# Row maxima of the later attention blocks masked on VectorE instead of TensorE, with some work reordered around them

### What is the reference?

```python
for l in range(DEPTH):                       # DEPTH = 2
    mod = silu(c) @ ada_w[l] + ada_b[l]
    sh1, sc1, g1, sh2, sc2, g2 = split(mod, 6)
    h = rms_norm(x, norm1_g[l]) * (1 + sc1) + sh1
    x = x + g1 * token_mixer(h)              # [8 attention heads x 64 | 4 mLSTM heads x 128] @ w_out
    h = rms_norm(x, norm2_g[l]) * (1 + sc2) + sh2
    x = x + g2 * conv_ffn(h)                 # (silu(conv(h @ up_a)) * (h @ up_v)) @ down
return rms_norm(x, final_g)

# in token_mixer: attention has a compressed, a selected and a window branch, 2 key groups
s_s, s_w = masked scores of the selected and of the window branch
p = exp(s - max over allowed keys); o = p @ v / sum(p)
mq, mk = split(silu(causal_dwconv(m_qk)), 2) # mLSTM queries and keys
```

### Which lines change?

Heads 16 to 31 of a layer no longer have the mask product; VectorE adds a mask `kmask` and takes the maximum in one instruction, and GpSimd builds that mask once per layer. The maxima of heads 15 and later, the convolution taps, the SiLUs, the gate scans and the sums of squares move to other steps. GpSimd makes a low part in one instruction of up to 2048 columns instead of four, except for one unit, and two of them now stand ahead of the first hidden low part. One `ada_turns` of layer 0 moves from ahead of the output projection's last unit to the middle of it.

```diff
@@ -98,8 +98,8 @@
 MAXES = [(b, h) for b in range(NBLK) for h in range(R)]
 WHOLE = 16
 NE = WHOLE + 2 * (len(MAXES) - WHOLE)
-MAX_A = {0: 16, 1: 17, 2: 18, 3: 19, 4: 20, 5: 22, 6: 23, 7: 24, 8: 26, 9: 27, 10: 28, 11: 29, 12: 30, 13: 31}
-MAX_B = {4: 21, 7: 25}
+MAX_A = {0: 15, 2: 18, 3: 19, 4: 20, 6: 23, 7: 24, 9: 27, 10: 28, 12: 30, 13: 31}
+MAX_B = {0: 16, 1: 17, 4: 21, 5: 22, 7: 25, 8: 26, 11: 29}
 W_OFF = [0, 512, 896, 1152]
 W_ALL = 1280
 
@@ -264,7 +264,10 @@
         den = att.place("den", [P, 2, 2])
         ssq = att.place("ssq", [P, TT, NH + MH])
         ssq2 = att.place("ssq2", [P, TT, NH + MH])
+        mask_at = aligned(att.at)
         sqj = att.place("sqj", [P, MD])
+        kmask = place("kmask", [P, T], at=mask_at)
+        assert mask_at + 4 * T <= union
 
         ffn = Region(ada_at, union)
         fy = ffn.place("fy", [P, 2, T])
@@ -320,6 +323,7 @@
         s_gat = sem("s_gat")
         s_S, s_nm, s_ST, s_exp, s_PV = (sem(n) for n in ("s_S", "s_nm", "s_ST", "s_exp", "s_PV"))
         s_nr, s_nrow = sem("s_nr"), sem("s_nrow")
+        s_mask = sem("s_mask")
         s_qm, s_cut = sem("s_qm"), sem("s_cut")
         s_gated, s_comb, s_asq = sem("s_gated"), sem("s_comb"), sem("s_asq")
         s_mS, s_mW, s_mWS = sem("s_mS"), sem("s_mW"), sem("s_mWS")
@@ -343,7 +347,7 @@
             return bank[2 * i], bank[2 * i + 1]
 
 
-        CONV_AT = {2: (MH, 2), 4: (MH, 1), 6: (MH, 0), 7: (MH + 2, 2), 9: (MH + 2, 1), 10: (MH + 2, 0)}
+        CONV_AT = {2: (MH, 2), 4: (MH, 1), 6: (MH, 0), 9: (MH + 2, 2), 10: (MH + 2, 1), 16: (MH + 2, 0)}
         C_BANK = (6, 7, 4, 5)
 
         def max_events(m):
@@ -591,17 +595,16 @@
             pool.drain().then_inc(s_const, 1)
             pool.drain().then_inc(s_flo, CREDIT)
 
+            def low(l, u):
+
+                pool.wait_ge(s_hi, l * UNITS + u + 1)
+                g.tensor_tensor(w_lo[:, slot_of(l, u), :], w_raw[:, slot_of(l, u), :],
+                                w_hi[:, u % HI, :].bitcast(F32), ALU.subtract).then_inc(s_lo, 1)
+
             def low_part(l, u, n):
                 pool.wait_ge(s_hi, l * UNITS + u + 1)
-                for i in range(4):
-                    cols = slice(i * n // 4, (i + 1) * n // 4)
-                    last = g.tensor_tensor(w_lo[:, slot_of(l, u), cols], w_raw[:, slot_of(l, u), cols],
-                                           w_hi[:, u % HI, cols].bitcast(F32), ALU.subtract)
-                last.then_inc(s_lo, 1)
-
-            def low(l, u):
-
-                low_part(l, u, SLOT)
+                g.tensor_tensor(w_lo[:, slot_of(l, u), 0:n], w_raw[:, slot_of(l, u), 0:n],
+                                w_hi[:, u % HI, 0:n].bitcast(F32), ALU.subtract).then_inc(s_lo, 1)
 
             def square(first, norm, c8):
 
@@ -649,6 +652,12 @@
                 g.memset(v_m[:, :, :, MD:MD + 1], 1.0)
                 pool.drain().then_inc(s_vone, 1)
                 for u in range(2, 15):
+                    if u == 12:
+                        pool.wait_ge(s_aused, AIN if l == 0 else 2 * AUNITS)
+                        g.memset(kmask[:], 0.0)
+                        pool.drain()
+                        g.affine_select(out=kmask[:, T - P:], in_=kmask[:, T - P:], compare_op=ALU.is_ge, fill=NEG,
+                                        base=0, pattern=[[-1, P]], channel_multiplier=1).then_inc(s_mask, 1)
                     if u in (4, 5):
                         low_part(l, u, 4 * 288)
                     else:
@@ -734,7 +743,14 @@
                 for q in range(3):
                     if q == 2:
                         pool.wait_ge(s_ws, 3 * l + 1)
-                    low(l, 16 + q)
+                        pool.wait_ge(s_hi, l * UNITS + U_UP + 1)
+                        for i in range(4):
+                            cols = slice(i * SLOT // 4, (i + 1) * SLOT // 4)
+                            last = g.tensor_tensor(w_lo[:, slot_of(l, U_UP), cols], w_raw[:, slot_of(l, U_UP), cols],
+                                                   w_hi[:, U_UP % HI, cols].bitcast(F32), ALU.subtract)
+                        last.then_inc(s_lo, 1)
+                    else:
+                        low(l, 16 + q)
                     for c8 in (2 * q, 2 * q + 1):
                         squared(c8)
                 squared(KD - 2)
@@ -745,13 +761,15 @@
                     g.tensor_tensor(hid_lo[:, f, :], ft[:, f % 2, :], hid_hi[:, f, :].bitcast(F32), ALU.subtract)\
                         .then_inc(s_flo, 1)
 
+                low(l, U_UP + 2)
+                low(l, U_UP + 3)
                 for f in range(KF):
-                    if f + 2 + U_UP < U_DOWN:
-                        low(l, U_UP + 2 + f)
-                    else:
+                    if f + 2 + U_UP >= U_DOWN:
                         d = f + 2 + U_UP - U_DOWN
                         k0, k1 = DOWN_K[d % 3]
                         low_part(l, U_DOWN + d, (k1 - k0) * 256)
+                    elif f > 1:
+                        low(l, U_UP + 2 + f)
                     hidden_low(l, f)
                 for q in range(4):
                     for d in range(3 * q + 2, min(3 * q + 5, UNITS - U_DOWN)):
@@ -990,8 +1008,8 @@
                         s.activation(tiny[:], eps[:], ACT.Exp)
 
                 for z, (b, kb) in enumerate(STEPS):
-                    if z == 13:
-                        for c8 in range(2, 2 * MH):
+                    if z in (10, 17):
+                        for c8 in range(2, MH + 2) if z == 10 else range(MH + 2, 2 * MH):
                             conv_silu(c8)
                     if z == 15:
                         high(l, U_OUT + 1)
@@ -1606,6 +1624,10 @@
                     dve.drain()
                     v.tensor_tensor(ib, ib, brow, ALU.subtract)
                     dve.drain()
+
+                def gate_rows():
+
+                    one = ones[0:MH, 0:1].broadcast_to([MH, T])
                     v.tensor_tensor_scan(fb, one, ib, -3.0e38, ALU.mult, ALU.max)
                     dve.drain()
                     v.tensor_tensor(mrow, brow, fb, ALU.add)
@@ -1623,13 +1645,17 @@
                     for i, e in enumerate(max_events(m)):
                         dve.wait_ge(s_S, l * NE + e + 1)
                         if m < WHOLE:
-                            out, src = nmx[:, b, 2 * h:2 * h + 2], bank[6 + e % 2][:, 0:2 * n]\
-                                .rearrange("p (b n) -> p b n", b=2)
+                            src = bank[6 + e % 2][:, 0:2 * n].rearrange("p (b n) -> p b n", b=2)
+                            v.tensor_reduce(out=nmx[:, b, 2 * h:2 * h + 2], in_=src, axis=AX.X, op=ALU.max,
+                                            negate=True).then_inc(s_nm, 1)
                         else:
-                            out, src = nmx[:, b, 2 * h + i:2 * h + i + 1], bank[6 + e % 2][:, 0:n]
-                        v.tensor_reduce(out=out, in_=src, axis=AX.X, op=ALU.max, negate=True).then_inc(s_nm, 1)
-
-                for m in range(WHOLE):
+                            src = bank[6 + e % 2][:, 0:n]
+                            v.tensor_tensor_reduce(out=src, in0=src, in1=kmask[:, T - n:T], scale=-1.0,
+                                                   scalar=3.0e38, op0=ALU.add, op1=ALU.min,
+                                                   accum_out=nmx[:, b, 2 * h + i:2 * h + i + 1]).then_inc(s_nm, 1)
+
+                dve.wait_ge(s_mask, l + 1)
+                for m in range(WHOLE - 1):
                     maxima(m)
 
                 def gated(b):
@@ -1673,10 +1699,13 @@
                         maxima(MAX_B[z])
                     if z in CONV_AT:
                         conv_tap(*CONV_AT[z])
-                    if z == 13:
+                    if z == 12:
                         gate_scan()
-                    if z == LAST[b] and b >= 1:
-                        squares(b - 1)
+                    if z == 14:
+                        gate_rows()
+                    if z - 1 in LAST[1:]:
+                        squares(LAST.index(z - 1) - 1)
+                squares(NBLK - 2)
 
                 def mixer_low(c8):
                     dve.wait_ge(s_mhi, l * KD + c8 + 1)
@@ -1980,6 +2009,8 @@
 
                 for e in range(2):
                     for kk in range(nk):
+                        if n == 1 and e == 1 and kk == 0:
+                            ada_turns(AOUT // 2 - 1)
                         if n == 2 * L and e == 1 and kk == nk - 3:
                             sum_squares(n, (0,))
                         if n == 2 * L and e == 1 and kk == nk - 1:
@@ -2132,8 +2163,7 @@
                                      start=False, stop=True)
                         else:
                             ps = bank[6 + e % 2]
-                            m(ps[:, 0:keys], q, qk[:, J_K + 2 * i + gr, 0:keys], start=True, stop=False)
-                            last = m(ps[:, t * P:keys], identb[:], tri[:], start=False, stop=True)
```

(8 more changed lines are left out.)

### What does the profiler show before the change?

The page is one execution under the profiler, slowest core; times in us unless marked ns, Lnnn a source line. Parts: engine busy times, 40 slices in busy tenths (PEclk is TensorE's granted clock), DMA queues, the critical chain, the costliest instruction groups (busy, mean ns, idle before and its releaser), DMA issues.

```text
span 1422.1 us, 17779 instructions
## 1 busy us (share of the span) xinstructions
PE 1387.6 (98%) x6913; PEld 1150.9 (81%) x6913; DVE 659.5 (46%) x1135; ACT 539.1 (38%) x740; POOL 711.0 (50%) x639
## 2 busy tenths in 40 slices
PE   5999999998999999999999999999999999999998
PEld 5888878887878888888888888787887888888886
DVE  5855357589554445543154455675463122111111
ACT  5413363663533333321142235455454333332112
POOL 3554235345365555546654533525356556555562
PEclk8999999999999999999999999999999999999999
DMA  9832120133276666564342312000133333323231
GB/s 363 282 106 90 60 89 1 60 113 125 61 236 192 191 194 193 174 206 161 112 142 69 119 61 89 30 1 1 60 90 89 89 107 101 89 90 107 85 105 59
DMA packets 181993, 163.21 MB, mean 115 GB/s; under 512 B 16053, under 2 KB 147605, under 8 KB 181909
## 3 DMA queue, kind: packets, MB, share of 16 engines
q1 hardware_dynamic: 180720, 161.83, 35.7%
q10 hardware_dynamic: 1189, 0.25, 0.1%
HBM read 159.96 MB, written 2.10 MB: 114 GB/s over the span
## 4 chain that ended last, share of the span: by engine, by line
PE 78%; issue 7%; POOL 4%; DVE 4%; ACT 3%; POOLq 2%; DMA 1%; DVEq 1%; SPq 0%; ACTq 0%
PE psum L1883 19%; PE psum L1885 19%; PE psum L1884 19%; PE psum L1931 5%; PE psum L1932 4%; PE psum L1934 3%; POOL w_lo L598 2%; PE psum L2282 1%; ACT w_hi L819 1%; POOLq L679 1%; PE psum L1942 1%; DVE psum L1320 1%; PE psum L2048 1%; POOLq L680 1%; POOL mixt L677 1%
## 5 line engine op out<-in xcount | busy, mean ns | idle before, releaser
L598 POOL TENSOR_TENSOR w_lo<-w_raw,w_hi 128x512 fp32r<-128x512 f32 (+2 forms) x412 | 510.4, 1270 | 514.7 <-ACT w_hi L819 514.6
L819 ACT ACTIVATE w_hi<-w_raw 128x2048 fp32r<-128x2048 f32 (+2 forms) x103 | 190.9, 1854 | 522.4 <-PE psum L1885 413.9
L1883 PE MATMUL psum<-h_hi,w_hi 128*128 128x512 f32 x896 | 355.5, 397 | 2.8 <-POOL w_lo L598 2.8
L1885 PE MATMUL psum<-h_hi,w_lo 128*128 128x512 f32 x896 | 349.8, 390 | 0.0
L1884 PE MATMUL psum<-h_lo,w_hi 128*128 128x512 f32 x896 | 349.5, 390 | 0.0
L1883 PEld LDWEIGHTS psum<-h_hi,w_hi 128*128 128x128 f32 x896 | 169.0, 189 | 37.2 <-POOL w_lo L598 3.8
L1885 PEld LDWEIGHTS psum<-h_hi,w_lo 128*128 128x128 f32 x896 | 168.6, 188 | 35.8
L1884 PEld LDWEIGHTS psum<-h_lo,w_hi 128*128 128x128 f32 x896 | 169.0, 189 | 33.2
L1883 PE MATMUL psum<-hid_hi,w_hi 128*128 128x512 f32 x384 | 150.9, 393 | 0.0
L1885 PE MATMUL psum<-hid_hi,w_lo 128*128 128x512 f32 x384 | 150.2, 391 | 0.0
L1884 PE MATMUL psum<-hid_lo,w_hi 128*128 128x512 f32 x384 | 150.0, 391 | 0.0
(11 more groups left out here) (322 smaller groups left out, 1862.7 us busy)
## 6 DMA issues: line engine op xcount, KB each, us to landing
w_raw<-in_ffn_up SPq DMA_DIRECT2D x88, 512.0 KB, 4.9
a_raw<-in_ada_w SPq DMA_DIRECT2D x56, 512.0 KB, 4.7
w_raw<-in_w_in SPq DMA_DIRECT2D x48, 512.0 KB, 4.4
w_raw<-in_ffn_down SPq DMA_DIRECT2D x32, 512.0 KB, 4.5
w_raw<-in_w_out SPq DMA_DIRECT2D x16, 512.0 KB, 4.3
a_raw<-in_ada_w SPq DMA_DIRECT2D x7, 1024.0 KB, 5.5
w_raw<-in_ffn_down SPq DMA_DIRECT2D x16, 384.0 KB, 3.0
a_mqk<-in_ada_w SPq DMA_DIRECT2D x4, 1024.0 KB, 9.6
```

The costliest lines, as they stand in the source:

```text
L598: last = g.tensor_tensor(w_lo[:, slot_of(l, u), cols], w_raw[:, slot_of(l, u), cols], w_hi[:, u % HI, cols].bitcast(F32), ALU.subtract)
L819: s.activation(w_hi[:, u % HI, 0:n], w_raw[:, r, 0:n], ACT.Copy).then_inc(s_hi, 1)
L1883: m(ps, l_hi, r_hi, start=first, stop=False)
L1885: return m(ps, l_lo, r_hi, start=False, stop=last)
```

### How fast was the old version?

| | |
|---|---|
| time, median of 3 | 1422.33 us (1421.31 to 1424.4) |
| time of the profiled execution | 1423.83 us |
| its span in the profile | 1422.1 us |
| TensorE (PE) busy | 1387.6 us, 98% |
| VectorE (DVE) busy | 659.5 us, 46% |
| ScalarE (ACT) busy | 539.1 us, 38% |
| GpSimd (POOL) busy | 711.0 us, 50% |
| chain that ended last | PE 78%, issue 7%, POOL 4%, DVE 4%, ACT 3% |
| TensorE's waits for a unit's low part | 2.8 us at L1883, 1.6 us at L1931 |

### Faster or slower?

The kernel needs nearly the same time, 0.22% more.

The changed kernel takes 1424.45 us (median of 20 runs, 1420.71 to 1433.64) where the kernel before takes 1422.83 us (20 runs, 1420.54 to 1424.4). The ratio is 1.0022, with a 95% interval of 1.0012 to 1.0033: slower by 0.2%, where 1413.5 us, 0.6% less, was forecast. Where they differ can be read nevertheless.

The account below looks back on a forecast made before the run. TensorE was taken to bound the kernel nearly everywhere, busy for 98% of the span. Terms of -5 - 5.5 + 1.5 + 2.5 - 2 = -8.5 us gave about 1413.5 us, between 1406 and 1420.5.

Parts of the forecast that it names:

- its fuller steps: VectorE in the attention: its instruction grows by a mask read and a written output, but stays behind TensorE; plus 1.5 us.
- the way to a slower kernel that the forecast named: Attention: VectorE becomes the bound with slower masked maxima, half a microsecond more in 28 steps; about 1428 us; slower 0.08.
- The mask products: Masked score products, both layers: 32 pairs take 0.48 us instead of 0.65 us without the mask; minus 5.5 us.
- The second SiLU burst: Each layer: one more table-load pair, 1.28 us each, TensorE held some 2 us; plus 4 us, less 1.5 us.
- The turn: Layer 0's last output unit: `ada_turns` behind 24 products finds its sum ready; 6.7 us less 2 us, net minus 5 us.
- the wait for squares that was foreseen: Layer 0, behind the moved turn: feed-forward products arrive before VectorE and GpSimd have the squares; 2 us given back.
- GpSimd's low parts: Longer GpSimd instructions and earlier low parts take about 2 us off the 4.4 us TensorE waits for them.

### Why the forecast of 1413.5 us was wrong

**The main cause.** The change got slower because it moved row maxima behind other VectorE work inside the attention, and SiLUs and taps with them. With maxima, SiLUs and taps back in their old places, and all else of the change kept, the kernel took 0.9959 of the time before (0.9945 to 0.9973); with them moved it took 1.0022 (1.0012 to 1.0033). The moves cost 0.63%, about 9 us by these ratios, more than all else gained (0.41%, about 5.8 us). Putting back the maxima alone or the SiLUs and taps alone gave ratios of 0.9978 and 0.9975, whose intervals lie wholly below that of the changed kernel, and overlap that of both put back. So it takes the two together to lose: the maxima moved alone (0.9975) or the SiLUs and taps moved alone (0.9978) still leave the change a gain, and the times don't tell which weighs more. The trace shows the maxima as the larger wait: TensorE waits for them 5.5 us in both layers instead of 0.8 us, as the list of its waits in the changed kernel has it (L2166 is the score product of a maximum, L2258 the product with the values, L2244 a score product of a step, L1912 and L1960 are products with weights; total us, times, longest):

```profile
PE psum L2166 <- DVE nmx L1653: 5.5, 10, 0.9
PE psum L2258 <- ACT pt L1019: 2.6, 2, 1.3
PE psum L2244 <- ACT late_craw L987: 1.0, 2, 0.5
PE psum L1912 <- POOL w_lo L601: 1.0, 1, 1.0
...
PE psum L1960 <- POOL w_lo L601: 0.8, 2, 0.4
```

The same two waits in the kernel before (L2130 and L2228 there):

```profile
PE psum L2228 <- ACT pt L1001: 1.0, 2, 0.5
PE psum L2130 <- DVE nmx L1630: 0.8, 2, 0.4
```

With the maxima alone put back in the changed kernel, layer 0's attention went from 94.52 us to 89.74 us; some 1.7 us of that, an estimate, are half of the 3.4 us that the changed kernel spent there at half clock. That the order does it was seen from two sides: with the mask products put back on TensorE in the new order, the attention took 94.7 us with TensorE's full work and full clock, and with VectorE's mask alone in the old order it took 90.0 us, as before (90.4 us).

**The step that failed.** The forecast priced the moved SiLUs, and put the moves of the maxima at nothing, without a reason. It took VectorE to be "behind TensorE" and allowed 1.5 us for its fuller steps; TensorE's waits for maxima alone grew by 4.7 us (0.8 us to 5.5 us). What counts is where each maximum stands in VectorE's program: a score bank comes free only when the maximum before it has been read, and in the new order that stands behind a gating of 1.1 us. VectorE's load hardly changed: its work in the attention is 57.9 us for 57.2 us. So the way to a slower kernel that the forecast named, masked maxima so slow that VectorE becomes the bound, is not what happened either. (Its terms add up to -8.5 us, from 1422.33 us to 1413.8 us; 1413.5 us is that, rounded.)

**The mask products were mis-sized: -5.5 us forecast, -0.8 us measured, not clear of noise** (mask alone on the kernel before: 1421.5 us against 1422.31 us, interval of the ratio 0.9984 to 1.0002). TensorE's busy time did fall by 2.3 us a layer, about the 2.7 us forecast. But the products lay where TensorE would else have waited: for the gating of the last block (0.4 us to 1.2 us a layer) and for the exponential behind the SiLUs (0.5 us to 1.0 us). The distance of two starts tells what TensorE spends; what it saves also needs the next release to be early enough.

**The second SiLU burst made TensorE wait as foreseen, for 1.3 us and not 2 us a layer.** Forecast were some 2 us a layer behind the later taps. The trace after has the wait, in ScalarE's rows of a timeline of layer 0 (L920 is SiLU, L1019 the exponential).

```profile
269.67 1.28 ACT L920 ACT_TABLE_LOAD   x1
272.27 1.29 ACT L920 ACTIVATE mqk<-mqk 128x512 f32<-128x512 f32 x2 [1.32 <-DVE mqk L1553]
273.58 1.28 ACT L1019 ACT_TABLE_LOAD   x1
274.87 1.94 ACT L1019 ACTIVATE pt<-psum 128x1024 f32<-128x1024 f32 x2
```

SiLU waits 1.32 us for the taps behind a gating, two table loads stand around it, and TensorE's values then wait 1.3 us. The Trainium skill's page "ScalarE: Activation LUTs" (section "What ACT_TABLE_LOAD costs") gives about 1283 ns for a table load; the trace agrees with 1.28 us. With the maxima in their old places the wait of 1.3 us was still there, and yet layer 0 took 89.74 us with two bursts and 89.83 us with one. So what this wait costs depends on the order around it. In layer 1 of that kernel the clock fell behind the same wait, so a cost by way of the clock isn't ruled out.

**The turn held, somewhat smaller: -5 us forecast, -3.2 us measured** when moved alone on the kernel before (ratio 0.9976, 0.9963 to 0.9989). The wait of 4.67 us and the 2 us of slow products went; the wait for squares that was foreseen came (0.8 us), and in the trace with the turn moved alone a half-clock stretch of 6.8 us came behind it, as long as the one that went.

**GpSimd's low parts held in the trace, untested alone.** TensorE's waits for them went from 4.4 us to 1.8 us (1.0 and 0.8 us in the list above), for 2 us forecast. In five traces with the undivided instructions they were 1.8 to 3.4 us, in three with the divided ones 4.0 to 5.2 us.

**The clock takes a share, and is not the main cause.** The 20 runs after have a mean granted clock of 0.989, 28 runs of the kernel before 0.993. That is 15.5 us against 10.0 us of full-clock time withheld, an estimate ((1 - 0.9891) x 1422 us and (1 - 0.9930) x 1422 us); the difference is more than the 3 us that the kernel loses. Run by run, time and clock go together (correlation -0.96 in the 20 runs): the four runs over 1430 us have 0.984 or 0.985, the fastest 0.994. But the kernel with both moves put back has 0.990, some 13.7 us withheld, and takes 7 us less in median; and the one with the mask products back has 0.992 and takes 1425.5 us. So between the moves and no moves the clock makes under 2 us. It goes with the spread and with part of the loss; the order makes the rest. What exactly lets it fall in one execution or layer and not in the other stays open: with the maxima put back, layers 0 and 1 had the same waits, and layer 1 alone had the half-clock stretch.

### What carries over to other kernels?

An operation taken off the busiest engine gains only until the next release on the chain; look at what ends last once it is gone, step by step, before pricing it by its own duration. When work moves in an in-order engine's program, ask what its result frees: a maximum that frees a score bank is urgent even on an engine that is busy for 60% of the time, and must stand ahead of work whose result is needed later, as a block's gating here (TensorE waited 0.4 us a layer for it with the maxima in front). Take a bundle apart: here the moved turn gained, the mask did no harm, and two moves beside them cost more, together, than all gains.

### What did the runs show of the hardware?

- VectorE's mask, maximum and accumulation in one instruction cost hardly more than the plain maximum: the records show two operations (0.70 us for 512 columns, and a read of the accumulator of 0.14 us) that overlap, so that two events take 1.40 us from the first start to the last end (239.00 to 240.40 us after) where two plain maxima take 1.29 us.
- The clock fell to half (236.1 us after, 929.0 us after) with no TensorE wait over 0.9 us in the attention ahead of it. The Trainium skill's page "TensorE: Matmul & The Clock Gate" (section "A second HAM failure mode: psum-queue depth-cycling") tells of another kernel, in which short idle pieces between groups of products make the clock swing. The trace agrees so far: 2.1 us idle in 26.1 us, in pieces, stood ahead of the fall. But with the maxima put back the same waits stood in both layers, and the clock fell in one alone.
- GpSimd's subtraction of 2048 columns in one instruction takes 4.63 us on average, where four of 512 columns kept it busy for 5.1 us (425.8 us for 83 times four).
